# Last stage of a streaming-encoder layer: norms, residuals and squares by pairs of feature tiles

## The diff under test

Tiles are handled in pairs: one square, one accumulation, one scaling and one residual add cover two feature tiles (728 or 720 columns). ScalarE handles the residual pair of the step before, not that of the same step. Buffers of residual inputs hold pairs: four for chunks 0 and 1, eight of their own for chunk 2, three for the second residual. The root and the reciprocal become a logarithm and an exponential on ScalarE. The accumulators of the first two norms hold two blocks of columns, so their statistics take two matmuls each. The down units of the last two tiles are put in another order, the last down weight comes through a bfloat16 copy in device memory, and the loads of embedding tiles wait for the second residual of chunk 0, and from the ninth on for embedding units too. The core of the diff:

```diff
+        rY = scr[0]
+        accH = pair(scr[1].base)
+        SQH = [pair(scr[3].base), pair(scr[5].base)]
+        SQY = [pair(scr[7].base), pair(scr[9].base)]
+        XR = [pair(GU[2].base + 2 * CW * i) for i in range(4)] + [pair(R0 + 8736 + 2 * CW * i) for i in range(8)]
+        accY = pair(GU[2].base + 8 * CW)
...
+        HR = [pair(R0 + 165376), pair(R0 + 165376 + 2 * CW), pair(dtmp[5].base)]
...
-        dn_units = [(m, c) for m in range(14) for c in range(3)] + [(14, 0), (14, 1), (15, 0), (15, 1), (14, 2), (15, 2)]
...
-        follow = {}
-        for X in (1, 2):
-            for u, ms in enumerate(spread(13)):
-                follow[("out", X, u + 3)] = [(X - 1, m) for m in ms]
-        for u, ms in enumerate(spread(7)):
-            follow[("gu", u + 1)] = [(2, m) for m in ms]
-        for u, ms in enumerate(spread(9)):
-            follow[("e", u)] = [(1, m) for m in ms]
-            follow[("e", u + 11)] = [(2, m) for m in ms]
-
-        sums_due = {("out", 1, 1): (0, ("y", 0)), ("out", 2, 1): (0, ("y", 1)), ("out", 2, 2): (0, ("h", 0)),
-                 ("gu", 0): (16, ("y", 2)), ("gu", 1): (0, ("h", 1)), ("gu", 8): (16, ("h", 2)),
-                 ("dn", 45): (11, ("f", 0)), ("dn", 46): (11, ("f", 1)), ("e", 0): (9, ("f", 2))}
...
+        dn_units = [(m, c) for m in range(14) for c in range(3)] + [(14, 0), (15, 0), (14, 1), (15, 1), (14, 2), (15, 2)]
...
+        follow = {("out", c, q): [(c - 1, q)] for c in (1, 2) for q in range(8)}
+        for u in range(6):
+            follow[("gu", u)] = [(2, u)]
+        follow[("gu", 6)] = [(2, 6), (2, 7)]
+        for q in range(8):
+            follow.setdefault(("e", q * 11 // 8), []).append((1, q))
+            follow.setdefault(("e", 13 + 2 * q), []).append((2, q))
+        follow[("dn", 43)] = [(0, 0)]
+        follow[("dn", 44)] = [(0, q) for q in (1, 2, 3)]
+        follow[("dn", 45)] = [(0, q) for q in (4, 5, 6)]
+        follow[("dn", 46)] = [(0, 7)]
+
+        sums_due = {("out", 1, 1): (8, ("y", 0)), ("out", 2, 1): (8, ("y", 1)), ("out", 2, 4): (0, ("h", 0)),
+                 ("gu", 0): (16, ("y", 2)), ("gu", 1): (16, ("h", 1)), ("gu", 8): (24, ("h", 2)),
+                 ("dn", 44): (11, ("f", 0)), ("dn", 46): (11, ("f", 1)), ("e", 0): (9, ("f", 2))}
...
-                pool.wait_ge(*at("p_dn", (15, 0) if m < 4 else (15, 1) if m < 8 else (14, 2) if m < 10 else (15, 2)))
+                if m < 8:
+                    pool.wait_ge(*at("p_dn", (15, m // 4)))
+                    pool.wait_ge(*at("d_h2", (0, (3, 5, 6, 7)[min(m, 3)])))
+                else:
+                    pool.wait_ge(*at("p_dn", (14, 2) if m < 10 else (15, 2)))
+                    pool.wait_ge(*at("p_ple", (m - 7, 0)))
...
+            for n in range(24):
+                c, q = divmod(n, 8)
+                t0, w = CH[c]
+                if n >= 3:
+                    sp.wait_ge(*at("d_h2", divmod(n - 3, 8)))
+                sp.dma_start(out=HR[n % 3].v(slice(None), cols(c)), in_=h1_d[q // 2][:, q % 2 * 2:q % 2 * 2 + 2, t0:t0 + w]).then_inc(*sig(f"ld_xr{n % 3}", 16 + n, 16))
+                if n == 2:
+                    sp.wait_ge(*at("ld_cast_d"))
+                    sp.wait_ge(*at("p_dn", (13, 2)))
+                    sp.dma_start(out=Wd[1].v(), in_=wd15_d).then_inc(*sig("ld_wd15", 0, 16))
...
-                mm(PS[6 + j % 2].v(cols(c)), ONESF.v(), stat_src[kind](c).v(cols(c)), True, True).then_inc(*sig("p_st", (kind, c)))
...
+                    for e in range(2):
+                        x = mm(PS[6 + j % 2].v(cols(c)), ONESF.v(), stat_src[kind](c).v(e, cols(c)), e == 0, e == 1)
...
-                act.activation(out=stat_dst[kind](c).v(cols(c)), in_=PS[6 + j % 2].v(cols(c)), func=AF.Sqrt, scale=1.0 / D, bias=EPS).then_inc(*sig("a_rt", (kind, c)))
...
+                v = stat_dst[kind](c).v(cols(c))
+                act.activation(out=v, in_=PS[6 + j % 2].v(cols(c)), func=AF.Ln, scale=1.0 / D, bias=EPS).then_inc(*sig("a_rl", (kind, c)))
+                act.wait_ge(*at("a_rl", (kind, c)))
+                act.activation(out=v, in_=v, func=AF.Exp, scale=-0.5).then_inc(*sig("a_rt", (kind, c)))
...
+            def h1_rest(pairs):
+                for c, q in pairs:
+                    act.wait_ge(*at("d_h1", (c, q)))
+                    for m in (2 * q, 2 * q + 1):
+                        act.activation(out=fT(c, m)[:, cols(c)], in_=Hb[c % 2].v(m, cols(c)), func=AF.Identity, scale=GV.v(slice(16 + m, 17 + m))).then_inc(*sig("a_fT", (c, m)))
+                    if q:
+                        j = sqy_log.index((c, q))
                         if j >= 2:
+                            act.wait_ge(*at("d_acch", sqy_log[j - 2]))
                     elif c:
                         act.wait_ge(*at("p_st", ("h", c - 1)))
+                    act.activation(out=(SQH[j % 2] if q else accH).v(slice(None), cols(c)), in_=Hb[c % 2].v(two(q), cols(c)), func=AF.Square).then_inc(*sig("a_sqh", (c, q)))
+
+            for i in range(24):
+                c, q = divmod(i, 8)
+                root(("out", c, 1) if q == 0 else ("out", c, 4) if q == 2 else None)
+                act.wait_ge(*at("p_out", (c, 2 * q + 1)))
+                if q:
+                    j = sqy_log.index((c, q))
                     if j >= 2:
+                        act.wait_ge(*at("d_acc", sqy_log[j - 2]))
+                elif c:
+                    act.wait_ge(*at("p_st", ("y", c - 1)))
+                act.activation(out=(SQY[j % 2] if q else accY).v(slice(None), cols(c)), in_=banks(i, c), func=AF.Square).then_inc(*sig("a_sqy", (c, q)))
+                for m in (2 * q, 2 * q + 1):
+                    if c == 2 and m % 4 == 0:
+                        act.wait_ge(*at(f"st_h{m // 4}", 0))
+                    act.activation(out=Hb[c % 2].v(m, cols(c)), in_=PS[i % 3 * 2 + m % 2].v(cols(c)), func=AF.Identity, scale=GV.v(slice(38 + m, 39 + m))).then_inc(*sig("a_y", (c, m)))
+                h1_rest(follow.get(("out", *divmod(i - 1, 8)), []))
...
-                dve.reciprocal(out=v, in_=v).then_inc(*sig("d_r", (kind, c)))
...
+            def h1_steps(pairs):
+                for c, q in pairs:
+                    H = Hb[c % 2].v(two(q), cols(c))
+                    dve.wait_ge(*at("a_rt", ("y", c)))
+                    dve.wait_ge(*at("a_y", (c, 2 * q + 1)))
+                    dve.tensor_tensor(out=H, in0=H, in1=both(rY.v(cols(c)), CH[c][1]), op=ALU.mult).then_inc(*sig("d_t", (c, q)))
+                    dve.wait_ge(*(at(f"ld_xr{q % 4}", c * 8 + q) if c < 2 else at(f"ld_x{q}", "own")))
+                    dve.wait_ge(*at("d_t", (c, q)))
+                    dve.tensor_tensor(out=H, in0=H, in1=XR[q % 4 if c < 2 else 4 + q].v(slice(None), cols(c)), op=ALU.add).then_inc(*sig("d_h1", (c, q)))
+
+            for i in range(24):
+                c, q = divmod(i, 8)
+                if q:
+                    j = sqy_log.index((c, q))
+                    dve.wait_ge(*at("a_sqy", (c, q)))
+                    if q > 1:
+                        dve.wait_ge(*at("d_acc", (c, q - 1)))
+                    dve.tensor_tensor(out=accY.v(slice(None), cols(c)), in0=accY.v(slice(None), cols(c)), in1=SQY[j % 2].v(slice(None), cols(c)), op=ALU.add).then_inc(*sig("d_acc", (c, q)))
+                h1_steps(follow.get(("out", c, q), []))
+                add_h(follow.get(("out", *divmod(i - 1, 8)), []))
...
+            def h2_step(c, q):
+                Fm = FF[c].v(two(q))
+                dve.wait_ge(*at("a_rt", ("f", c)))
+                dve.wait_ge(*at("a_F", (2 * q + 1, c)))
+                dve.tensor_tensor(out=Fm, in0=Fm, in1=both(rF[c].v(), CH[c][1]), op=ALU.mult).then_inc(*sig("d_f", (c, q)))
+                dve.wait_ge(*at(f"ld_xr{(c * 8 + q) % 3}", 16 + c * 8 + q))
+                dve.wait_ge(*at("d_f", (c, q)))
+                dve.tensor_tensor(out=Fm, in0=Fm, in1=HR[(c * 8 + q) % 3].v(slice(None), cols(c)), op=ALU.add).then_inc(*sig("d_h2", (c, q)))
```

More of the change, by code:

```diff
@@ L1525, in build_program @@
         WdP = A.at(R0 + 160896, (5632,), BF16)
-        scr = [A.at(R0 + 160896 + CW * i, (364,), F32) for i in range(7)] + [A.at(R0 + 172160 + CW * i, (364,), F32) for i in range(3)]
-        XR, SQ, accY, accH, rY = scr[0:4], scr[4:6], scr[6:8], scr[8], scr[9]
+        scr = [A.at(R0 + 160896 + CW * i, (364,), F32) for i in range(11)]
+        pair = lambda off: A.at(off, (2, 364), F32)
+        rY = scr[0]
[4 more added lines that the diff above has]
+        accY = pair(GU[2].base + 8 * CW)
         T1, T2, SG = [[A.at(R0 + 95744 + CW * (3 * j + i), (364,), F32) for i in range(3)] for j in range(3)]
@@ L1531, in build_program @@
         dtmp = [A.at(mixT.base + 22528 + CW * i, (364,), F32) for i in range(8)]
-        accF, SQF, HR = dtmp[0:3], dtmp[3:5], dtmp[5:8]
-        rF = [A.at(R0 + 165376 + CW * c, (w,), F32) for c, (_, w) in enumerate(CH)]
-        HR = HR + [A.at(R0 + 165376 + CW * 3, (364,), F32)]
+        accF, SQF = dtmp[0:3], dtmp[3:5]
```

(135 more changed lines are left out.)

73 lines of the change are left out of this document (18 added, 55 removed).

## The computation

```python
h = h + rms_norm(mix @ w_out, g_post_mix)
f = rms_norm(h, g_pre_ffn)
f = (silu(f @ w_gate) * (f @ w_up)) @ w_down
h = h + rms_norm(f, g_post_ffn)
return h + sigmoid(h @ w_ple_gate) * (p @ w_ple)

# rms_norm(x, g) = x / sqrt(mean(x*x over 2048 features) + 1e-6) * g
```

## Baseline

| what | value |
|---|---|
| time, median of 3 runs | 2300.01 us (2299.43 to 2311.14) |
| the profiled execution's own time | 2305.14 us |
| its span, slowest core (core 3) | 2303.4 us |
| spans of the 8 cores | 2285.9 to 2303.4 us |
| mean granted TensorE clock, per core | 0.966 to 0.971 |
| TensorE matmuls busy | 2048.0 us, 89% of the span |
| VectorE busy | 903.5 us, 39% |
| ScalarE busy | 643.0 us, 28% |
| TensorE's share of the chain that ended last | 73% |

### Profiler output for the unedited kernel

How to read it: one execution, slowest core, us unless ns; L and a number is a source line. 1 busy time by engine, 2 the same in 40 slices (tenths; PEclk the granted TensorE clock), 3 DMA queues, 4 the chain that set the end, 5 groups by cost and what they waited for, 6 DMA issues and landing times.

```text
span 2303.4 us, 38442 instructions; the slowest of 8 cores (2285.9 to 2303.4 us)
## 1 busy us (share of the span) xinstructions
PE 2048.0 (89%) x13896; PEld 1233.1 (54%) x13896; DVE 903.5 (39%) x1854; ACT 643.0 (28%) x1346; POOL 107.0 (5%) x189
## 2 busy tenths in 40 slices
PE   4869889999777787696789999999999999999599
PEld 2436444444544454464446666666666666666355
DVE  3767533332455555425562222222222100002663
ACT  3545323323444344344440111011011111111321
POOL 0000000001000101000000000000000000001000
PEclk9989999999999999898889999999999999999899
DMA  9573173466485656545447555433443334335551
GB/s 226 157 140 70 37 119 56 74 102 101 64 123 84 101 91 99 111 134 140 117 116 134 113 108 108 90 69 70 74 74 72 64 76 77 76 63 147 156 131 68
DMA packets 94152, 232.14 MB, mean 101 GB/s; under 512 B 11792, under 2 KB 57872, under 8 KB 84496
## 3 DMA queue, kind: packets, MB, share of 16 engines
q0 software_dynamic: 43792, 157.53, 39.8%
q1 hardware_dynamic: 50176, 72.16, 10.5%
HBM read 352.43 MB, written 43.14 MB: 172 GB/s over the span
## 4 chain that ended last, share of the span: by engine, by line
PE 73%; DVE 8%; DMA 7%; issue 7%; ACT 4%; DVEq 1%; ACTq 0%; SPq 0%
PE ps L1663 47%; PE ps L383 16%; PE ps L1222 8%; PE ps L1314 2%; DMA arena<-xT_nat 1%; DMA ckv_out<-arena 1%; DMA gp_out<-arena 1%; DMA arena<-xT_own 1%; DMA arena<-h_d 1%; DVE arena L1468 1%; DVE arena L1843 1%; DVE arena L1887 1%; DVE arena L1424 1%; ACT arena L1752 1%; DVE arena L1417 0%
## 5 line engine op out<-in xcount | busy, mean ns | idle before, releaser
L1663 PE MATMUL ps<-arena 128*128 128x364 bf16 (+1 forms) x7986 | 1254.5, 319 | 78.7 <-DVE arena L1853 28.9
L1663 PEld LDWEIGHTS ps<-arena 128*128 128x128 bf16 x7986 | 782.6, 98 | 550.4 <-issue 99.8
L383 PE MATMUL ps<-arena 128*128 128x512 bf16 (+8 forms) x2972 | 484.0, 325 | 63.6 <-DVE arena L845 25.7
L383 PEld LDWEIGHTS ps<-arena 128*128 128x128 bf16 (+3 forms) x2972 | 251.5, 105 | 288.0 <-issue 106.3
L1222 PE MATMUL ps<-arena 128*128 128x128 bf16 (+3 forms) x2044 | 260.1, 280 | 24.7 <-DVE arena L1468 17.9
L1876 DVE TENSOR_TENSOR arena<-ps,arena 128x364 f32<-128x364 f32 (+1 forms) x132 | 70.6, 535 | 430.4 <-PE ps L1663 429.9
L1776 ACT ACTIVATE arena<-arena 128x364 f32<-128x364 f32 (+1 forms) x132 | 67.0, 507 | 540.9 <-DVE arena L1876 540.9
L1222 PEld LDWEIGHTS ps<-arena 128*128 128x128 bf16 x2044 | 146.8, 101 | 99.2 <-issue 37.4
L1372 ACT ACTIVATE arena<-ps,arena 128x1024 bf16<-128x1024 f32 (+4 forms) x116 | 104.7, 905 | 162.9 <-DVE arena L1419 96.4
L1898 DVE TENSOR_TENSOR arena<-arena 128x364 f32<-128x364 f32 (+1 forms) x45 | 24.1, 536 | 283.9 <-ACT arena L1790 277.3
L1314 PE MATMUL ps<-arena 128*128 128x128 bf16 x704 | 60.2, 225 | 55.7 <-ACT arena L1372 16.7
(11 more groups left out here) (151 smaller groups left out, 1089.8 us busy)
## 6 DMA issues: line engine op xcount, KB each, us to landing
arena<-w_gu_p POOLq DMA_DIRECT2D x44, 1024.0 KB, 8.6
arena<-w_down_p POOLq DMA_DIRECT2D x16, 1408.0 KB, 9.9
arena<-xT_nat SPq DMA_DIRECT2D x16, 1024.0 KB, 7.1
arena<-c_ckvT POOLq DMA_DIRECT2D x16, 1024.0 KB, 17.4
arena<-c_ckv POOLq DMA_DIRECT2D x16, 1024.0 KB, 12.0
wple_d<-w_ple_p POOLq DMA_DIRECT2D x16, 576.0 KB, 10.7
arena<-wple_d POOLq DMA_DIRECT2D x16, 576.0 KB, 8.9
wo_d<-w_out_p POOLq DMA_DIRECT2D x16, 512.0 KB, 5.8
```

The lines of the kernel that those rows point to most:

```text
L383: return pe.matmul(out, lhsT=lhsT, rhs=rhs, start=start, stop=stop, skip_group_check=True)
L1663: return pe.matmul(out, lhsT=lhsT, rhs=rhs, start=start, stop=stop, skip_group_check=True)
```

## Expected

TensorE was taken to bound the last stage, where only its idle gaps could be won. 2300 - 65 (idle) - 10 (slow matmuls) + 4 (statistics matmuls) = 2229, stated as 2234 us, 8 in 10 between 2222 and 2262.

## Timing with the edit

The kernel now needs 3.4% less time.

The changed kernel took 2224.72 us (median of 4 runs, 2223.88 to 2227.23) against 2303.86 us for the kernel before on the same chip: a ratio of 0.9658, 95% interval [0.9645, 0.9671], or 79 us less. The forecast was 2234 us, 2222 to 2262.

The account below looks back on a forecast made before the run.

Parts of the forecast that it names:

- TensorE is the limit: Last stage: only gaps between TensorE's matmuls can be won; 73 of 78.7 us idle in reach, 65 won, 8 left.
- the lag should vanish: Projection of chunks 1 and 2: pairs, one pair behind, take either engine about 4 us against 4.92 us of matmuls.
- Behind the down projection: Embedding matmuls wait for chunk 0's residual; pairs in a ring of three, embedding tiles held back, finish inside four tiles.
- The reciprocals leave VectorE: The 2.43 us reciprocal leaves VectorE; a logarithm and an exponential add about 1 us to ScalarE.
- 10 us back from slow matmuls: Two gappy stretches at granted clock 0.86 and 0.79: filled gaps should return about 10 us of slow matmuls.
- 4 us for the second statistics matmuls: Six statistics sums become two float32 matmuls each, at most 0.95 us apiece, adding about 4 us.
- new joints rarely close fully: Reason for forecasting 2234 us when the terms summed to 2229 us.
- The strongest way to the other side: Late embedding tiles make each of the first twelve embedding units wait about 6 us, eating the whole gain: 2306 us.

## Review

### Why the prediction was right, and what it mis-sized

The main cause of the 79 us: with single tiles, and ScalarE and VectorE waiting for each other on every one, a round of the first residual took 3.50 us against 2.46 us of matmuls, so TensorE idled at each sum that needed the last tile. Single tiles in turns put back, under the projection alone, took 2255.7 us (31 us more than 2224.7); put back under the gate units as well, 2263.5 us (39 us more). The second cause is the second residual of chunk 0: with its later sum, its early embedding loads and its small ring of buffers all put back, the kernel took 2241.5 us (17 us more).

Step by step:

- TensorE is the limit, with 73 us of idle in reach, 65 to be won and 8 left at the joints: the idle fell from 78.7 to 13.0 us, by 65.7 us; 5.6 of the 13.0 are the untouched wait for projection weights, so 7.4 were left. Right.
- A pair takes either engine about 4 us against 4.92 us of matmuls, so the lag should vanish: ScalarE comes round in 4.88 us, 1.54 us of it spent waiting for TensorE, so its own work is 3.3 us. Right in kind, and better than said. The prediction named pairs and the one-pair delay in one breath. The runs tell them apart: pairs in turns take 5.48 us a round and cost 10 us, single tiles one pair behind cost about 5 us (one execution), and only both put back give the 31 us. What a pair saves is a hand-over more than work: in turns, a single tile takes 3.50 us and a tile in a pair 2.74 (half of 5.48), while two VectorE operations in a row take 0.98 us and the pair 0.91, only 0.07 us less. The delay takes ScalarE's wait for the add out of the round.
- The Trainium skill, "VectorE: DVE Perf Modes", under "The TRN2 errata — SBUF-src ops pay a fixed extra latency per instruction", gives (N+151)/0.96 ns for a float32 `tensor_tensor` add; an estimate from it is 536 ns for 364 columns and 916 ns for 728. The traces agree, with means of 536 and 915 ns, the slightly narrower tiles of chunk 2 included.
- Behind the down projection, pairs in a ring of three, with embedding tiles held back, should finish chunk 0's residual inside the four tiles left: VectorE ended it at 2074.1 us, 3.4 us before the first embedding unit started. Right, but not for each reason named, and the sum of chunk 0, taken one unit earlier, was not among them. With the embedding loads early the kernel took 2225.2 us, 0.5 more; with the sum later 2224.4 to 2230.8 us; with both 2236.6 us, 12 more; with both and the old small ring 2241.5 us, 17 more. The residual's reads landed in 12.9 us beside the embedding loads when it was late as well, in 8.5 us with the early loads alone, in 4.7 us as changed; only the late one had no time to spare.
- The reciprocals leave VectorE: true, and with square root and reciprocal put back the median was about 3 us higher, not separable from the spread of the runs.
- The mis-sized terms: 10 us back from slow matmuls, less 4 us for the second statistics matmuls, a net 6 us, where busy time fell by 14.0. The 4 us hold: a float32 matmul shows as two records, 12 records came on top, and at the changed kernel's 0.37 us of busy time a record (11.0 us for 30) they cost 4.4 us by my estimate. So it is the 10 us that was too small; the slow matmuls gave back about 18 us. Before, 18 float32 records had taken 10.2 us, those over 360 columns 0.87 us each right behind the gaps against 0.48 after, and single bfloat16 matmuls between two waits took 0.31 to 0.46 us against one every 0.154 us in a steady stretch. The 5 us added because "new joints rarely close fully" weren't needed. Forecast were 66 us less, measured 79; these 8 and 5 us are the difference. The result lies near the low end of the range of 2222 to 2262 us, and it missed 2234 us by 9 us and not 13 only because the kernel before measured 3.9 us above the 2300 us that the sum started from, which is luck.
- The strongest way to the other side, embedding tiles arriving too late behind the residual, 2306 us: they landed in 5.8 us, no embedding unit waited for one, and nothing of it came. With the sum of chunk 0 later and the loads still held back TensorE did wait for them, for 2.5 us.

What stays open: if the two parts add, the runs that put them back make 39 and 17 us, 56 of 79. About 23 us lie in what these two left as changed. In the first part TensorE then idled 32.6 us against 44.3 before; the roots, the spread over 13 units, the single-tile loads and the places of the sums were not put back with the rest. Inside the first embedding unit it idled 11.0 us against 15.0, and behind that unit 13.5 us before, 6.6 after and 4.6 with the second residual put back; the change also reordered the embedding units (twelve tiles of chunks 0 and 1 first, not ten) and moved the points at which chunks 1 and 2 are handled among them, and no run put that back. Tried alone were only the roots (about 3 us) and one-tile operations everywhere (5 us).

The clock, as rows show it: before the change it stood at 1.00, that is 2.4 GHz, from 1040 to 1056 us, at 0.50, 1.2 GHz, from 1074 to 1079 us, right behind the gap of 17.4 us, with 15 matmuls in 5 us, and at 0.99 in the stretch behind that:

```profile
1040.00:1056.00 16.00, 16.00 (x106) 10.09 (x105) 8.54 (x19) 7.04 (x16) 0.00 (x0) 1.00 0.83 201
1074.00:1079.00 5.00, 5.00 (x15) 2.43 (x16) 2.93 (x7) 2.55 (x6) 0.00 (x0) 0.50 0.24 68
1079.00:1115.00 36.00, 35.73 (x230) 22.57 (x228) 20.17 (x35) 17.36 (x39) 0.53 (x1) 0.99 0.52 117
```

The Trainium skill, "TensorE: Matmul & The Clock Gate", under "What's actually happening", calls the throttled state the default that activity releases; the three rows fit it. Gaps cost more than their length: 65.7 us of them had about 18 us of slow matmuls behind them, by the estimate above.

### What to carry to other kernels

When two engines hand each tile to each other and back, add up one whole round with its hand-overs and compare it with the limiting engine's time for the same tile; if the round is longer, let one engine work a step behind, or let each hand-over cover two tiles. Here either removed most of the 31 us: 5 were left with the delay alone, 10 with pairs alone. Before holding loads back to protect others, look at whether the protected ones are on the path at that moment: here it paid only when they were late. And price a removed gap of TensorE at its length plus the slow matmuls behind it.

### What the runs showed of the hardware

A logarithm and an exponential in sequence, nine times among sigmoid-like functions, need no more table loads than the square root did: three loads of 1.28 us at the roots against four before, and four again with the square root put back. The Trainium skill, "ScalarE: Activation LUTs", under "Table sets: the hidden batching unit", has both functions in one set; the trace agrees, as no load stands between the two. The loads of ScalarE's tables at the roots, of the kernel before and of the changed one:

```profile
L1740 ACT ACT_TABLE_LOAD x4 | 5.1, 1283 | 4.1 <-PE ps L1663 4.0
L1773 ACT ACT_TABLE_LOAD x3 | 3.8, 1283 | 4.1 <-PE ps L1695 4.1
```

Residual loads of 364 KB landed after 12.9 us (median of five) where sixteen embedding loads of 576 KB were issued in the same 30 us, with the sum of chunk 0 later and the embedding loads early, and after 3.3 us where one was, with the sum later alone.
